# The second product of a feed-forward layer by seven products for eight, with its norm taken per token

**Profile.** How to read it: one execution, slowest core, us unless ns; L and a number is a source line. 1 busy time by engine, 2 the same in 40 slices (tenths; PEclk the granted TensorE clock), 3 DMA queues, 4 the chain that set the end, 5 groups by cost and what they waited for, 6 DMA issues and landing times.

```text
span 2324.2 us, 22648 instructions
## 1 busy us (share of the span) xinstructions
PE 2109.0 (91%) x6682; PEld 1216.5 (52%) x6682; DVE 1281.8 (55%) x3004; ACT 693.1 (30%) x1501; POOL 616.2 (27%) x549
## 2 busy tenths in 40 slices
PE   9999999999899999999988787889999998887776
PEld 8868885468775754454432232257544544332222
DVE  3993117550340137666666667533566666766664
ACT  1112102110201113444443343424334444343442
POOL 0210000000000003454554444400144444444442
PEclk9999999999999999999999999999999999999999
DMA  5444343444454329999999999973599999999997
GB/s 225 145 157 160 139 151 129 176 166 145 151 213 159 131 82 359 421 421 421 421 422 421 422 422 422 422 311 117 228 421 421 422 422 422 422 422 422 422 421 326
DMA packets 98442, 703.09 MB, mean 303 GB/s; under 512 B 11136, under 2 KB 11648, under 8 KB 13248
## 3 DMA queue, kind: packets, MB, share of 16 engines
q0 software_dynamic: 73856, 537.17, 55.7%
q1 hardware_dynamic: 20880, 147.33, 17.5%
q10 hardware_dynamic: 3632, 17.63, 1.9%
HBM read 700.51 MB, written 1.05 MB: 302 GB/s over the span
## 4 chain that ended last, share of the span: by engine, by line
PE 55%; DMA 30%; ACT 5%; issue 5%; DVE 4%; POOL 0%; DVEq 0%; POOLq 0%; ACTq 0%
DMA arena<-uv,expert_index 30%; PE acc L514 24%; PE aux L883 12%; PE acc L542 4%; PE aux L736 4%; PE acc L479 3%; PE aux L479 2%; PE acc L806 2%; PE acc L893 1%; ACT arena L1343 1%; ACT arena L1346 1%; ACT L1343 1%; ACT L1335 1%; DVE arena L1995 1%; DVE arena L1551 1%
## 5 line engine op out<-in xcount | busy, mean ns | idle before, releaser
L883 PE MATMUL aux<-arena 128*128 128x512 f32 x2048 | 1008.8, 622 | 183.3 <-ACT arena L1346 178.6
L1995 DVE SCALAR_TENSOR_TENSOR arena<-arena 128x1024 f32<-128x1024 f32 x512 | 633.6, 1238 | 425.7 <-DMA arena<-uv,expert_index 425.1
L1096 POOL DMA_INDIRECT arena<-uv,expert_index x512 | 588.4, 1149 | 1007.3 <-PE aux L883 618.2
L883 PEld LDWEIGHTS aux<-arena 128*128 128x128 f32 x2048 | 368.5, 193 | 723.4 <-ACT arena L1346 433.1
L1343 ACT ACTIVATE arena<-ident,dots 128x128 f32<-128x128 f32 x512 | 205.2, 401 | 697.8 <-DVE arena L1995 695.5
L514 PE MATMUL acc<-x,w_ring 128*128 128x256 f32 x1648 | 360.2, 381 | 7.6 <-DVEq L1744 2.7
L514 PEld LDWEIGHTS acc<-x,w_ring 128*128 128x128 f32 x1648 | 315.0, 191 | 52.0 <-issue 3.8
L514 PE MATMUL acc<-arena,w_ring 128*128 128x256 f32 x1032 | 224.4, 380 | 2.4 <-DVE arena L1615 1.6
L514 PEld LDWEIGHTS acc<-arena,w_ring 128*128 128x128 f32 x1032 | 196.1, 190 | 29.6 <-DVE arena L1615 2.0
L1346 ACT ACTIVATE arena<-arena,gate 128x128 f32<-128x128 f32 x512 | 205.4, 401 | 17.0
L1068 POOL IOTA arena<- 128x512 int32 x1 | 0.6, 558 | 502.9 <-DVEq L1744 502.9
(11 more groups left out here) (297 smaller groups left out, 1469.4 us busy)
## 6 DMA issues: line engine op xcount, KB each, us to landing
w_ring<-stream SPq DMA_DIRECT2D x139, 1024.0 KB, 4.8
arena<-uv,expert_index POOLq DMA_INDIRECT x512, 14.8
first_query_weights<-first_heads ACTq DMA_DIRECT2D x4, 1024.0 KB, 14.7
row_vectors<-rows ACTq DMA_DIRECT2D x3, 1024.0 KB, 12.5
scratch<-keys ACTq DMA_DIRECT2D x2, 1024.0 KB, 6.3
arena<-ret_out_held ACTq DMA_DIRECT2D x2, 1024.0 KB, 7.2
x<-first_heads ACTq DMA_DIRECT2D x2, 1024.0 KB, 4.7
arena<-rows ACTq DMA_DIRECT2D x1, 1024.0 KB, 4.6
```

Of the source, the lines that this page charges most:

```text
L883: last = nc.tensor.matmul(AUX[2 * tt + c][:, :], DG[:, slot, :], G[:, row(slot), D + c * 512:D + (c + 1) * 512], start=False, stop=closes)
L1096: pool.indirect_dma_start(G[:, row(s), :], None, uv, bass.IndirectOffsetOnAxis(ap=EIDX[:, par, s:s + 1], axis=0),).then_inc(gathered[s % R ...
L1995: v.scalar_tensor_tensor(G[:, row(slot), 0:D], G[:, row(slot), 0:D], 1.0, HTM[:, tt, :], ALU.mult, ALU.mult, accum_out=HD[:, slot:slot + 1 ...
```

**Starting point.**

- median of the timed runs: 2324.63 us
- the profiled execution's own time: 2325.9 us
- its span in the trace: 2324.2 us
- TensorE matmul busy: 2109.0 us (91%), 6682 records
- VectorE busy: 1281.8 us (55%)
- ScalarE busy: 693.1 us (30%)
- granted TensorE clock, mean: 0.988
- second FFN product, in the trace: 510.35 to 586.76 us
- from there to the gate's product: 586.76 to 598.88 us

**Computes.**

```python
hn = rms_norm(h, g_ffn_pre[i])
f_gate, f_up = jnp.split(hn @ w_ffn_in[i], 2, axis=-1)
f = (jax.nn.silu(f_gate) * f_up) @ w_ffn_out[i]          # 256x2816 by 2816x1024
h = h + rms_norm(f, g_ffn_post[i])
h = h + jax.nn.sigmoid(h @ w_ple_gate[i]) * (p[i] @ w_ple[i])
```

**Patch.** The second FFN product becomes a seventh unit of the seven-products scheme: 11 steps of seven matmuls of 512 columns, with `F` (split by VectorE into `SPLIT_F`) as the stationary operand. Its result `FO` is token-major. ScalarE squares it with a running sum per token; VectorE takes the root's reciprocal of two columns, multiplies the identity by it, and TensorE multiplies `FO` with these diagonals, which turns it to channel-major and scales it at once. VectorE multiplies by the gain and adds to `X0` from PSUM, bank by bank, and the gate's product waits for the parts of `X0` it reads. The tiles of `w_ffn_out` lie in the stream in the new order. The helpers of the first product take the unit, the operands and the number of steps as arguments; what they do for units 0 to 5 is the same.

```diff
+SEVEN_UNITS = [(first_block("ffn_in") + STEPS * u, STEPS, 512) for u in range(FFN_UNITS - 1)]
+SEVEN_UNITS += [(first_block("ffn_in") + STEPS * (FFN_UNITS - 1), STEPS, 256), (first_block("ffn_out"), FT // 2, 512)]
+FFN_OUT = FFN_UNITS
...
+        SPLIT_F = region(75, 2 * FT, P)
+        FO = region(97, 2 * TT, 2 * S)
...
@@ TensorE
-            pairs_and_sums(F, FT, need_f_once)
+            for j in range(FT // 2):
+                seven_step(FFN_OUT, j, F, SPLIT_F, lambda j: pe.wait_ge(f_stored, j + 1), STEPS)
+                if j == 2:
                     turn_f(FFN_UNITS - 1, 0)
             pe.wait_ge(p_loaded, 16)
+            pe.wait_ge(first_copied, FFN_OUT + 1)
+            pe.wait_ge(banks_read, 7 * FFN_OUT + 3)
             pairs(PT, 2, 8)
-            need_input()
-            pairs(X0, KT, 8)
+
+            def turn_back(s):
+
+                for k in (2 * s, 2 * s + 1):
+                    for tt in range(TT):
+                        at = (k % 2) * S + tt * P
+                        last = nc.tensor.matmul(AUX[s][:, at:at + P], FO[:, 2 * tt + k // 4, k % 4 * P:(k % 4 + 1) * P],
+                                                DG[:, tt, :], start=True, stop=True)
+                last.then_inc(f_back, 1)
+
+            pe.wait_ge(f_scaled, 1)
+            for s in range(4):
+                turn_back(s)
+
+            def need_x(k):
+                if k % 2 == 0:
+                    pe.wait_ge(f_added, k // 2 + 1)
+
+            pairs(X0, KT, 8, need_x)
...
@@ ScalarE
             store_f(FFN_UNITS - 1, 0)
-            squares_of_copies()
-            root(RS)
+            copy_first(FFN_OUT)
+
+            for tt, c, read, unused in ((0, 0, 2, U1), (1, 1, 5, U2), (1, 0, 6, U3), (0, 1, 7, U4)):
+                act.wait_ge(banks_read, 7 * FFN_OUT + read)
+                nc.scalar.activation(unused, FO[:, 2 * tt + c, :], ACT.Square,
+                                     accum_out=SQ[:, c, tt:tt + 1]).then_inc(f_squared, 1)
+            root(RF)
...
@@ VectorE
+                if unit + 1 == FFN_UNITS:
+                    split_f(0)
+                    split_f(1)
+                combine(unit + 1, 0)
+                ffn_products(unit)
+            combine(FFN_OUT, 1)
             gate_f(FFN_UNITS - 1)
-            copy_out(MO)
-            add_normed("g_ffn_post", None)
-            dve.sem_inc(input_ready, 1)
+            for j in range(2, FT // 2):
+                split_f(j)
+                combine(FFN_OUT, j)
+            add_products(FFN_OUT, *(FO[:, q, :] for q in (0, 2, 1, 3)))
+            dve.wait_ge(f_squared, 4)
+            link(v.tensor_tensor(RF[:, :], SQ[:, 0, :], SQ[:, 1, :], ALU.add))
+            rooted(RF[:, :], v.tensor_scalar(RF[:, :], RF[:, :], 1.0 / D, EPS, ALU.mult, ALU.add))
+            for tt in range(TT):
+                last = v.tensor_scalar(DG[:, tt, :], IDENT[:, :], RF[:, tt:tt + 1], None, ALU.mult)
+            last.then_inc(f_scaled, 1)
+            for s in range(4):
+                dve.wait_ge(f_back, s + 1)
+                for k in (2 * s, 2 * s + 1):
+                    last = v.scalar_tensor_tensor(X0[:, k, :], AUX[s][:, (k % 2) * S:(k % 2 + 1) * S], col("g_ffn_post", k),
+                                                  X0[:, k, :], ALU.mult, ALU.add)
+                last.then_inc(f_added, 1)
...
@@ layout of the stream
-    t += _tiles(f("w_ffn_out")[0], _cm(seq(8), FT))
+    for j in seq(FT // 2):
+        t += _tiles(f("w_ffn_out")[0], [(2 * j + k, 4 * half + a) for k, half in ((0, 0), (0, 1), (1, 1), (1, 0))
+                                        for a in seq(4)])
```

More of the change, by code:

```diff
@@ L65, with first_block @@
 BLOCKS = sum(n for _, n in STREAM)
-FFN0 = sum(n for _, n in STREAM[:[name for name, _ in STREAM].index("ffn_in")])
+def first_block(name):
+    return sum(n for _, n in STREAM[:[other for other, _ in STREAM].index(name)])
 FFN_UNITS = 6
 STEPS = KT // 2
+SEVEN_UNITS = [(first_block("ffn_in") + STEPS * u, STEPS, 512) for u in range(FFN_UNITS - 1)]
+SEVEN_UNITS += [(first_block("ffn_in") + STEPS * (FFN_UNITS - 1), STEPS, 256), (first_block("ffn_out"), FT // 2, 512)]
+FFN_OUT = FFN_UNITS
+SEVEN_STEP0 = [sum(n for _, n, _ in SEVEN_UNITS[:u]) for u in range(len(SEVEN_UNITS) + 1)]
 HELD = sum(n for _, n in STREAM[:[name for name, _ in STREAM].index("peer_q0") + 1])
@@ L307, in build @@
         RF = sb("rstd_ffn", [P, TT])
+        SQ = sb("ffn_square_sums", [P, 2, TT])
         def psum(name):
@@ L314, in build, with seven_sums @@
         SEVEN = {1: ACC[0], 6: ACC[1], 2: ACC[2], 7: ACC[3], 5: AUX[0], 4: AUX[1], 3: AUX[2]}
[L316 to L321, removed]
+        def seven_sums(unit, j):
+            w = SEVEN_UNITS[unit][2]
+            t = QW[:, (SEVEN_STEP0[unit] + j) % 2, :, :].rearrange("p a b -> p (a b)")
             return t[:, 0:2 * w], t[:, 0:w], t[:, w:2 * w], t[:, 1024:1024 + w], t[:, 1536:1536 + w]
@@ L354, in build @@
         silu_done, f_ready, f_turned, f_stored = sem("silu_done"), sem("f_ready"), sem("f_turned"), sem("f_stored")
+        f_squared, f_scaled, f_back = sem("f_squared"), sem("f_scaled"), sem("f_back")
+        f_added = sem("f_added")
         input_ready = sem("input_ready")
@@ L453, in entered, with seven_step @@
                     ins.then_inc(w_free[slot], 1)
-            def seven_step(unit, j):
-                step, w = unit * STEPS + j, ffn_width(unit)
+            def seven_step(unit, j, x, split, x_there=None, split_there=0):
+                _, steps, w = SEVEN_UNITS[unit]
+                step = SEVEN_STEP0[unit] + j
                 b, slot = tile(None, w // 32)
                 b = b.rearrange("p a b -> p (a b)")
[L460 to L463, removed]
+                _, t1, t3, t2, t4 = seven_sums(unit, j)
+                a11, a12 = x[:, 2 * j, 0:P], x[:, 2 * j + 1, 0:P]
+                a22 = x[:, 2 * j + 1, P:2 * P]
+                s1, s2, s3, s4 = (split[:, 4 * j + q, :] for q in range(4))
                 operands = {1: (a11, b[:, 0:w]), 2: (a12, b[:, 3 * w:4 * w]), 3: (s4, b[:, 2 * w:3 * w]),
                             4: (a22, t4), 5: (s1, t1), 6: (s2, t2), 7: (s3, t3)}
-                if unit == 0:
-                    pe.wait_ge(x_scaled, j + 1)
+                if x_there:
+                    x_there(j)
                 order = (1, 2, 4, 5, 6, 7, 3) if step == 0 else (1, 6, 2, 7, 5, 4, 3)
@@ L470, in seven_step @@
                 for at, q in enumerate(order):
-                    if q == 5 and step == 0 or at == 1 and unit == 0 and j:
-                        pe.wait_ge(split_ready, j + 1)
+                    if split_there is not None and (q == 5 if step == 0 else at == 1):
+                        pe.wait_ge(split_ready, split_there + j + 1)
                     if q == 4 and step == 0 or at == 1 and step:
@@ L479, in seven_step @@
                     last = nc.tensor.matmul(SEVEN[q][:, 0:w], operands[q][0], operands[q][1],
-                                            start=(j == 0), stop=(j == STEPS - 1))
+                                            start=(j == 0), stop=(j == steps - 1))
                     if at == 0:
@@ L484, in seven_step @@
                         last.then_inc(steps_done, 1)
-                    elif j == STEPS - 1:
+                    elif j == steps - 1:
                         last.then_inc(product_ended, 1)
@@ L596, in folded_sums, with pairs_and_sums @@
                   .then_inc(sums_ready, 1)
-            def pairs_and_sums(x, kt, ready=None):
-                pairs(x, kt, KT, ready)
+            def pairs_and_sums(x, kt):
+                pairs(x, kt, KT)
                 n["folded"] += 1
@@ L657, in _ @@
                 for j in range(STEPS):
-                    seven_step(unit, j)
+                    seven_step(unit, j, X1, SPLIT, (lambda j: pe.wait_ge(x_scaled, j + 1)) if unit == 0 else None,
+                               0 if unit == 0 else None)
                     if unit == 0 and j == 1:
@@ L662, in _ @@
                         turn_f(unit - 1, j - 1)
[L664 to L669, removed]
-                    turn_f(FFN_UNITS - 1, 0)
[L671 to L680, removed]
-            pairs_and_sums(F, FT, need_f_once)
+            for j in range(FT // 2):
+                seven_step(FFN_OUT, j, F, SPLIT_F, lambda j: pe.wait_ge(f_stored, j + 1), STEPS)
+                if j == 2:
+                    turn_f(FFN_UNITS - 1, 0)
             pe.wait_ge(p_loaded, 16)
+            pe.wait_ge(first_copied, FFN_OUT + 1)
+            pe.wait_ge(banks_read, 7 * FFN_OUT + 3)
             pairs(PT, 2, 8)
-            need_input()
-            pairs(X0, KT, 8)
+            def turn_back(s):
[12 more added lines that the diff above has]
+            pairs(X0, KT, 8, need_x)
             need_input()
@@ L1065, in _ @@
                 link(last) if g < 3 else last.then_inc(pooled_ready, 1)
-            pool.wait_ge(input_ready, 7)
+            pool.wait_ge(input_ready, 6)
```

(60 more changed lines are left out.)

**Estimate beforehand.** The prediction took TensorE to bound the kernel where the change acts. Product -9.9 us and norm -1.7 us sum to -11.6 us, so 2324.63 - 11.6 = 2313.0 us, range 2309.5 to 2317.0.

**Outcome.** New time over old: 0.9955, so close to no change.

The kernel after the change took 2315.61 us (median of 6 runs, 2312.32 to 2317.06) beside 2325.11 us before (6 runs, 2324.07 to 2329.91): ratio 0.9955, 95% interval 0.9942 to 0.9968, so some 10 us less (9.5 by the medians, 7.4 to 13.5 by the interval). The profiled execution took 2317.06 us, the slowest of the six.

A forecast was written before the change was run, and what follows sets the result against it.

The forecast's parts named there:

- The product's term: Second FFN product: eleven steps of 6.01 us plus one pair of transposes, 66.5 us against 76.4, about 9.9 us less.
- That VectorE keeps the pace: Second product's steps: VectorE's combinations and splits take under 5.4 us, likely near 3.6, against 6.01, so no wait, entry included.
- The way to a slower kernel: Second product: VectorE needs over 7.2 us a step and paces all eleven, giving 13 us back, ending near 2326 us.
- The norm's term: Last product step to gate's first matmul: chain hidden under small product, some 10.4 us in place of 12.1, 1.7 less.
- should arrive at the end nearly whole: Second product and the stage behind the norm: TensorE is full there, so savings should reach the kernel's end nearly whole.

**Why the prediction was right, and where it was off.**

The main cause of the measured outcome: the second FFN product has an eighth fewer columns for TensorE to work through at an unchanged price of a column, and TensorE bounds this stretch. The product took 66.53 us for 76.41 before. With a plain product of the same matmul width (512 columns) and the new norm as after the change it took 75.97 us, and the kernel's gain was gone (2324.26 us beside 2326.52 before, the same within the interval). The norm, 10.48 us for 12.12 before, adds 1.6 us and, more than that, lets the product's gain pass: with the seven-products scheme and the old norm the product still took 66.53 us, but the norm's stretch 19.30 us, and the kernel 2325.51 us, as much as before within the interval.

- The forecast was 2313.0 us, in a range from 2309.5 to 2317.0; 2315.61 was measured, inside the range and 2.6 us above the likeliest case.
- The product's term: eleven steps of 6.01 us and a pair of transposes, 66.5 us and 9.9 less: measured 66.53 and 9.88.
- That VectorE keeps the pace, with some 3.6 us of work in a step of 6.01, the entry included: measured 3.7, VectorE waits 2.2 to 2.7 us for TensorE in the later steps, and TensorE has no gap at the entry. The way to a slower kernel, in which it needs over 7.2 us a step, was far off.
- The norm's term: sums, squares, root and diagonals in a chain of about 4 us under the small product of `PT` with its 6.9, and then 3.5 for turning back, 10.4 in all: measured 4.0, 6.9, 3.57 and 10.48. With the small product moved behind the norm, the 4.1 us stood open and the kernel took 2320.6 us.
- That what the stretch saves "should arrive at the end nearly whole" is the step that was mis-sized: 11.5 us were saved there, and the median fell by 9.5, the profiled span by 8.9. For the timed runs the loss is not clear of noise, as their interval, 7.4 to 13.5 us, holds 11.5; in the two profiled executions it is seen place by place. The sum left out that stretches which the change doesn't touch vary with the granted clock. In the profiled execution after the change the clock fell to 0.50 behind a wait of 2.66 us, where before it had stayed at 1.00 behind a wait of the same length, and the next 256 records took 1.44 us longer; another 1.44 were lost behind the first expert layer. With products of ones in these two waits the clock stayed at 1.00, the stretches took 55.36 and 22.09 us, and the kernel 2313.97 us. Luck went the other way too: 1.48 us of the smaller span were gained ahead of the change, nearly all in the first 17 us of the kernel, where 16 records took 5.50 us before and 3.72 after. The 1.0 us lost in the second half of the kernel stays unexplained: that part took 760.3 us in the two profiled kernels with a plain second product and 761.3 to 761.5 us in the four with the seven products.

**What to carry to other kernels.**

Price a change to TensorE's work by columns, from the kernel's own rows of the same operation: here 256 and 512 columns cost 0.43 and 0.86 us, so seven products for eight give an eighth, and half the weight loads give nothing where they already lie under the matmuls. A faster product is worth only what the stage behind it lets through: before changing the layout of a result, count how much of the next reduction had been hidden under the product, and move it to where TensorE has other work, in a form whose serial part is shorter than that work. When a gain of 10 us is to be read off two profiles, compare stretch by stretch with the granted clock beside it, since untouched stretches moved by 1.4 us between the two here, and one of them by 3.1 us over six profiled executions (55.35 to 58.40 us).

**What the runs showed of the hardware that was not expected.**

Waits of the same length, behind the same products, are followed by full clock in one execution and by half in another: 2.66 us idle, then 1.00 before the change and 0.50 after it. Half is the lower of the clock's two levels, 1.2 of 2.4 GHz. In the middle of the kernel this is shown between different kernels, each profiled once; for one and the same kernel the runs show only the mean granted clock, 0.988 to 0.991 over 27 runs of the kernel before. At the kernel's start the 16 records of the first sums took 5.50 us in the execution before and 3.72 us in the one after, in the same instructions. The Trainium skill, page "TensorE: Matmul & The Clock Gate", section "What's actually happening", calls the warm-up of a cold clock "run-variable": the same kernel measured different numbers of slow matmuls from run to run. The two starts fit that, with 1.8 us between them.

An idle time also costs more than its length. Behind 3.96 us of it, 32 records of 128 columns took 6.23 us for 3.57; behind 4.03 us, the granted clock over the six records of the channel sums was 0.58. With twelve products of ones, which give nothing, in a wait of the same length as the one behind which it fell, the clock stayed at 1.00, and what waited was not delayed (30.45 us from the gate's product either way); without them it fell there in four of five profiled executions.
